# A head's small matmuls in a float32 decoder layer, handed over between weight tiles one piece at a time

## What was changed

In `turns`, the parts of a step are no longer run through at once. Each `yield` inside the step now gives the turn back to the weight stream, so that six 128x288 matmuls stand between one part and the next. Only the order of TensorE's instructions changes.

```diff
                 for k, j, _, o in order:
                     while now[0] < k:
                         yield
-                    drain(step(j, o, head + j, i))
+                    yield from step(j, o, head + j, i)
                     yield
```

## What the kernel has to compute

```python
def token_mixer(h, ...):
    proj = h @ w_in                                    # D_MODEL 2048 -> all heads' q, f, v, gates
    o_hg, S_new = hgrn2_chunked(q, kk, logf, vv, st_hg)      # 16 heads, 128 x 128 state each
    y_a = head_rms_norm(o_hg, hg_norm_w) * silu(hg)
    h_ml, C_new, n_new, m_new = mlstm_chunked(...)           # 8 heads, 128 x 256 state each
    y_b = head_rms_norm(h_ml, ml_norm_w) * sigmoid(mo)
    merged = sigmoid(ga) * y_a + sigmoid(gb) * y_b
    return merged @ w_out, ...

# inside a chunk of HGRN2
    A = einsum('bhtk,bhtsk,bhsk->bhts', qc, exp(diff), kc)
    o = einsum('bhtk,bhkv->bhtv', qc * exp(b), S) + einsum('bhts,bhsv->bhtv', A, vc)
    S = exp(bL)[..., None] * S + einsum('bhsk,bhsv->bhkv', kc * exp(bL - b), vc)
```

## Where the time went without the edit

| | before |
|---|---|
| time, median of 3 | 2337.15 us |
| profiled execution, own time | 2335.63 us |
| its span | 2333.9 us |
| TensorE matmuls busy | 2252.3 us, 97% |
| TensorE weight loads busy | 2094.3 us, 90% |
| VectorE busy | 1094.4 us, 47% |
| ScalarE busy | 1009.1 us, 43% |
| GpSimd busy | 326.4 us, 14% |
| mean granted clock of TensorE | 0.984 of full |
| chain that ended last, TensorE's share | 92% |

### Its profile

The page is one execution under the profiler, slowest core; times in us unless marked ns, Lnnn a source line. Parts: engine busy times, 40 slices in busy tenths (PEclk is TensorE's granted clock), DMA queues, the critical chain, the costliest instruction groups (busy, mean ns, idle before and its releaser), DMA issues.

```text
span 2333.9 us, 42491 instructions
## 1 busy us (share of the span) xinstructions
PE 2252.3 (97%) x17440; PEld 2094.3 (90%) x17440; DVE 1094.4 (47%) x1433; ACT 1009.1 (43%) x1367; POOL 326.4 (14%) x452
## 2 busy tenths in 40 slices
PE   6889999999999999999999997999999999999997
PEld 3479999999999999898998986999999999999996
DVE  1235455455464444444444456455545555544443
ACT  4236454553554334443534435444444443433332
POOL 1010211211222212121111232000000000110000
PEclk9899999999999999999999998999999999999998
DMA  9967665666666576676665554666666655655552
GB/s 325 380 191 215 206 203 177 205 203 187 215 183 194 179 220 209 206 224 225 188 219 190 180 188 143 202 203 189 196 190 189 195 157 170 204 160 168 167 163 77
DMA packets 406624, 460.01 MB, mean 197 GB/s; under 512 B 14699, under 2 KB 379811, under 8 KB 405265
## 3 DMA queue, kind: packets, MB, share of 16 engines
q1 hardware_dynamic: 393856, 409.33, 55.7%
q0 software_dynamic: 11744, 46.03, 6.1%
q10 hardware_dynamic: 881, 2.57, 0.3%
HBM read 431.48 MB, written 26.39 MB: 196 GB/s over the span
## 4 chain that ended last, share of the span: by engine, by line
PE 92%; issue 3%; DMA 2%; ACT 1%; DVE 1%; POOL 0%; SPq 0%; POOLq 0%; ACTq 0%; DVEq 0%
PE ps L590 27%; PE ps L592 26%; PE ps L591 26%; PE ab L615 3%; PE R L569 2%; DMA uraw_x<-in_ada_w 1%; PE R L784 1%; PE R L811 1%; PE R L684 1%; DMA xT_spill<-xT 1%; DMA xtm<-in_x_sample 1%; PE ab L622 0%; PE R L765 0%; PE ab L701 0%; PE R L796 0%
## 5 line engine op out<-in xcount | busy, mean ns | idle before, releaser
L590 PE MATMUL ps<-xh,whi 128*128 128x288 f32 x3968 | 1200.6, 303 | 29.7 <-issue 12.7
L1384 DVE TENSOR_TENSOR wlo<-raw,whi 128x1024 fp32r<-128x1024 f32 x584 | 735.0, 1262 | 992.4 <-ACT whi L995 991.1
L592 PE MATMUL ps<-xh,wlo 128*128 128x288 f32 x3968 | 1174.8, 296 | 0.0
L591 PE MATMUL ps<-xl,whi 128*128 128x288 f32 x3968 | 1174.1, 296 | 0.0
L995 ACT ACTIVATE whi<-raw 128x1024 fp32r<-128x1024 f32 x584 | 615.5, 1057 | 819.5 <-PE ps L592 804.4
L590 PEld LDWEIGHTS ps<-xh,whi 128*128 128x128 f32 x3968 | 750.3, 189 | 94.8 <-issue 81.5
L591 PEld LDWEIGHTS ps<-xl,whi 128*128 128x128 f32 x3968 | 750.0, 189 | 0.0
L592 PEld LDWEIGHTS ps<-xh,wlo 128*128 128x128 f32 x3968 | 749.5, 189 | 0.0
L590 PE MATMUL ps<-ffh,whi 128*128 128x288 f32 x704 | 209.5, 298 | 0.0
L592 PE MATMUL ps<-ffh,wlo 128*128 128x288 f32 x704 | 207.5, 295 | 0.0
L591 PE MATMUL ps<-ffl,whi 128*128 128x288 f32 x704 | 207.2, 294 | 0.0
(11 more groups left out here) (365 smaller groups left out, 1609.5 us busy)
## 6 DMA issues: line engine op xcount, KB each, us to landing
raw<-in_w_in SPq DMA_DIRECT2D x288, 512.0 KB, 5.5
raw<-in_w_up SPq DMA_DIRECT2D x176, 512.0 KB, 3.8
araw<-in_ada_w SPq DMA_DIRECT2D x96, 512.0 KB, 4.8
raw<-in_w_down SPq DMA_DIRECT2D x88, 512.0 KB, 3.5
raw<-in_w_out SPq DMA_DIRECT2D x32, 512.0 KB, 3.4
araw_up<-in_ada_w SPq DMA_DIRECT2D x32, 512.0 KB, 4.6
uraw_x<-in_ada_w SPq DMA_DIRECT2D x30, 512.0 KB, 9.0
uraw<-in_ada_w SPq DMA_DIRECT2D x24, 512.0 KB, 7.1
```

The lines of the kernel that those rows point to most:

```text
L590: mm(o, whi[:, s, kk, cols], hi[:, kt0 + kk, :], start=first and kk == 0, stop=False)
L591: mm(o, whi[:, s, kk, cols], lo[:, kt0 + kk, :], start=False, stop=False)
L592: x = mm(o, wlo[:, s, kk, cols], hi[:, kt0 + kk, :], start=False, stop=last and kk == KC - 1)
L1384: TT(wlo[:, s], raw[:, s], whi[:, s].bitcast(F32), ALU.subtract).then_inc(lo_done, 1)
```

## On the chip

The edit cost 0.98% of the run time.

The changed kernel takes 2359.24 us (median of 4 runs, 2358.19 to 2360.22); the kernel before takes 2335.9 us (4 runs, 2334.37 to 2338.35). The ratio is 1.0098, 95% interval 1.0084 to 1.0112: 23.3 us slower.

A forecast was written before the change was run, and what follows sets the result against it. TensorE was taken to bound the kernel where the change acts: 104 more part-array visits add 47 us, vanished waits take off 15 us, net about +32 us on 2335.9 us, giving 2370 us, range 2350 to 2388.

The forecast's parts named there:

- TensorE bounds these stages, so nothing is there to be filled: Between 290 and 1300 us the first matmul of a weight tile found TensorE idle only 2.9 us in all.
- Cutting full-size work is free: Full-size small work, such as three transposes, goes in with no idle before its weight load, so cutting it costs nothing.
- Entering and leaving part-array work costs gaps on the load path: Load path idle 0.17 and 0.22 us on entering, 0.33 and 0.41 us before the first full-size load behind.
- Of 0.5 to 0.6 us of gaps 0.45 us are exposed, since a load runs a little ahead of its matmul: One visit to part-array work leaves about 0.5 to 0.6 us of load-path gaps, 0.45 us taken as exposed.
- A further visit costs 0.45 us, 104 of them 47 us: 6 more part-array visits in each of 16 HGRN2 heads, 1 more in each of 8 mLSTM heads: 47 us added.
- Vanished waits on TensorE's own matmuls give back 0.27 and 0.47 us: Waits inside "u" and "o" go; with 0.22 us inside "o", 16 x 0.96 = 15 us come off.
- The strongest way to the other side: Entry and exit gaps hidden by neighbouring full matmuls, only own waits vanish: 12 us less, 2325 us; faster by over 0.2%: 0.06.
- Together: Net of added visits and vanished waits in the HGRN2 and mLSTM heads: about +32 us.
- The other engines' slack takes the later results: Results come up to one and a half chunks later, weight splits run three chunks ahead; 1 or 2 us lost at most.

## Afterwards

### Why the prediction was right in its direction and cause, and too high in its size

The kernel became slower, 2359.2 us for 2335.9 us, because the change breaks work on part of TensorE's array (32 rows, or outputs 8 or 32 wide) into 104 more visits between full 128x288 matmuls. Each costs 0.27 to 0.40 us at its two edges, where the weight loads lose their lead over the matmuls; where the visit only takes the place of a wait inside the step, it adds 0.03 to 0.06 us. With the three steps whose work of this kind the change splits into more visits ("u" and "o" of HGRN2, "num" of mLSTM) kept whole and all else dealt out in parts, the kernel took 2335.8 us, as before; with only these three dealt out it took 2363.3 us. I had forecast 2370 us, within 2350 to 2388.

- *TensorE bounds these stages, so nothing is there to be filled.* Right. The first matmul of a weight tile found 2.9 us of idle time in 1010 us before, and the loss appears one for one: the steps' parts, priced in the trace, add up to 23.1 us of the 23.3 us.
- *Cutting full-size work is free.* Right. Such a small float32 instruction takes 0.11 us, whether nine stand together (1.00 us) or three and four alone (0.32 and 0.43 us).
- *Entering and leaving part-array work costs gaps on the load path.* Right, at each further visit. Coming from the stream the gap in was 0.16 to 0.17 us; the gap out was 0.20 to 0.33 us behind the parts of "o" and 0.11 us behind those of "u". The 0.22 us that I also took for an entry stands between two kinds of part-array work inside "o", and I took the same 0.22 us off again as a gap that vanishes. The Trainium skill, TensorEngine Tiling (Array Packing), section Key Properties, says that changing the tiling mode drains TensorE. By that rule, every further visit must leave such gaps and a cut inside full-size work none; the trace agrees, with those gaps around the visits and none before the full-size parts. No run here shows the drain itself.
- *Of 0.5 to 0.6 us of gaps 0.45 us are exposed, since a load runs a little ahead of its matmul.* This reason isn't what the trace shows. From one 128x288 matmul to the next, and from the stream into small full-size work, a load starts about 0.13 us, the distance of one matmul, ahead of its own: the three transposes of the kernel before load at 409.06 us and start at 409.19 us. At both edges of a visit that lead is gone. The loads of "u" and its matmuls both start at 394.79 us in the changed kernel, the stream's next load and matmul both at 395.21 us, and so it is at every such edge of the two traces between 280 and 1400 us.

```profile
409.19 0.49 PE L569 MATMUL R<-ident,Y 128*128 128x128 f32 x3
```

- *A further visit costs 0.45 us, 104 of them 47 us.* This is the term that was mis-sized. Where a cut hid no wait on an own matmul, a further visit measured 0.40 us in "u", 0.27 us in "o" (0.34 us if the vanished 0.22 us is counted apart, as I had), 0.28 us in "num" and, with adaLN chunks taken singly, 0.33 us. The gaps that I had it from, 0.33 and 0.41 us, stood behind 256-wide matmuls; behind the 128-wide ones of "o", three of its five visits, the gap was 0.20 to 0.22 us. But the gaps don't price a visit: "u" has the shortest, 0.16 and 0.11 us, and the dearest visit. What sets the rest of its price stays open.
- *Vanished waits on TensorE's own matmuls give back 0.27 and 0.47 us.* They did vanish, but they can't be booked apart from the visit that takes their place. With cuts at these two waits alone, "u" took 1.66 us for 1.63 and "o" 3.32 us for 3.26, and the kernel 2338.3 us (0.01% to 0.20% above the kernel before). My terms gave 0.16 us for the two cuts together, 0.09 us was measured; the time of the whole kernel is too coarse to tell these apart. The strongest way to the other side, 12 us less, rested on hidden gaps; they aren't hidden.
- *Together:* I had 16 x (6 x 0.45 - 0.96) + 8 x 0.45 = 31 us. Measured were 16 x (0.44 + 0.87) + 8 x 0.28 = 23.2 us. For a head, "u" came to 0.44 us where my terms give 0.63, "o" to 0.87 for 1.11, "num" to 0.28 for 0.45.
- *The other engines' slack takes the later results.* Right for the stages with the heads. They did wait longer, ScalarE 68.4 us for 19.7 on the end of "o", and VectorE 29.4 us on the end of "u":

```profile
ACT Y L1212 <- PE R L803: 68.4, 16, 4.4
```

```profile
DVE Sst L1573 <- PE R L784: 29.4, 16, 2.3
```

TensorE in the same stretch (278 to 1400 us) had these waits, and none of them is on a weight split of the stream:

```profile
PE ps L590 <- issue: 2.9, 1, 2.9
PE R L569 <- POOL WQ L1884: 2.0, 1, 2.0
PE R L569 <- DVE mY L1627: 1.5, 2, 0.7
PE R L569 <- DVE Y L1581: 0.8, 3, 0.3
```

Only the 1.5 and 0.8 us on `mY` and `Y` are waits on later results. The kernel before had 1.0 us of this kind, on `arg`, so later results cost about 1.3 us there; I had allowed 1 or 2.

### What to carry to other kernels

On an engine that is never idle, spreading small matmuls thin fills nothing, and it costs wherever the small ones use part of the array: keep all part-array work of a step in one visit, and cut only between full-size parts, which was free here. Price a cut by the distance between full matmuls on either side of it, not by busy time and not by the gaps between weight loads. A wait on the engine's own earlier matmul is not a saving if the cut that hides it leaves the part-array work: here the two cost nearly the same.

### What the runs showed of the hardware

- From one 128x288 matmul to the next, and from the stream into small full-size work, a weight load started about 0.13 us ahead of its matmul, and 0.03 us ahead on the way back from three small transposes, which cost nothing. At each edge between full-size and part-array work, load and matmul started together, within 0.01 us.
- The gap on the load path behind part-array work went with the width of the last matmul. On 32 rows it was 0.11 us behind 128 columns ("u"), 0.33 us behind 256 and 0.76 us behind 512 (`mK` against `mVM`); with narrow outputs it was 0.20 to 0.22 us behind 128 columns and 0.41 us behind the adaLN chunk's 256. The gap in was 0.16 or 0.17 us each time behind the stream, and 0.22 us between two kinds of part-array work ("o" before, `Qz` to `VM`).
- Inside one visit part-array instructions are cheap: six more instructions of "u" in the same visit cost 0.22 us (0.84 for twelve, 0.62 for six), eight more of an adaLN chunk 0.43 us (1.19 for sixteen, 0.76 for eight). Of the 0.76 us of an adaLN chunk alone, 0.33 us are its visit.
